# Compression products moved into the second chunk of the last shared projection, item loads re-ordered, and another PSUM bank for four transposes

## What was changed

Three things are changed. (1) Loads: items 0 and 1 stay ahead of in2's first group of raw weights, items 2 to 4 and four small loads go behind it. (2) Slots: items 13, 14, 17, 20, 21, 22 take the late slots in place of 13 to 18, so 15, 16, 18 and 19 go to early slots, as the compression products free them. (3) Order: `blocks` and the compression products move into in2's second chunk, the transposes of the slc keys and the slc scores move later, and the rest of the own work is re-ordered; the late small loads now go ahead of item 20 (before: 16). In block 1, the four transposes of stick-breaking's q and k use the output bank OB in place of the transposition bank TR, those four start one quarter earlier and stand closer together, the moba output products stand two quarters later, and two sliding-window transposes six and four quarters later.

```diff
-FIRST_LATE = 13
-FIRST_LAST = 23
+NEW_SLOT = {**{i: i for i in range(EARLY_SLOTS)}, 13: 7, 14: 8, 17: 9, 20: 10, 21: 11, 22: 12, 23: 13, 24: 14, 25: 15}
...
+def used_before(i):
...
+    return i - sum(j <= i for j in NEW_SLOT)
...
 def slot_of(i):
...
-    if i < FIRST_LATE:
-        return i % EARLY_SLOTS
-    if i < FIRST_LATE + LATE_SLOTS:
-        return i - FIRST_LATE + EARLY_SLOTS
-    if i < FIRST_LAST:
-        return slot_of(i - EARLY_SLOTS - LATE_SLOTS)
-    if i < FIRST_LAST + LAST_SLOTS:
-        return i - FIRST_LAST + EARLY_SLOTS + LATE_SLOTS
-    return slot_of(i - N_SLOTS)
+    return NEW_SLOT[i] if i in NEW_SLOT else slot_of(used_before(i))
...
 def counted(i):
...
 PLAN = {
...
-    "fox": (90, 14, (0, 7, 10), 3, 4, 17), "moba": (152, 12, (0, 3, 9), 3, 4, 15), "swa": (240, 7, (0, 3), 3, 4, 10), "qt_sb": (161, 3),
+    "fox": (90, 14, (0, 7, 10), 3, 4, 17), "moba": (152, 12, (0, 3, 9), 3, 4, 17), "swa": (240, 7, (0, 3), 3, 4, 10), "qt_sb": (160, 2), "qt_swa": (211, 217, 229, 233),
...
     42: [("qt", "cmp", 3)],
-    45: [("qt", "slc", 0), ("blocks",)],
-    48: [("qt", "slc", 1)],
-    52: [("qt", "slc", 2)],
-    54: [("qt", "slc", 3)],
-    57: [("so", "slc", 0)],
-    59: [("so", "slc", 1), ("coef", "slc", 0)],
-    63: [("so", "slc", 2), ("coef", "slc", 1), ("ln_a",), ("so", "slc", 3), ("ms", "ln"), ("coef", "slc", 2)],
-    63.5: [("hidden", 0), ("hidden", 1), ("hidden", 2), ("ln_b",), ("coef", "slc", 3)],
+    43: [("blocks",)],
+    50: [("hidden", 0), ("qt", "slc", 0)],
+    52: [("ln_a",), ("qt", "slc", 1), ("ms", "ln")],
+    53: [("hidden", 1)],
+    55: [("qt", "slc", 2)],
+    56: [("hidden", 2)],
+    58: [("qt", "slc", 3)],
+    60: [("hidden", 3)],
+    63: [("so", "slc", 0)],
+    63.5: [("so", "slc", 1), ("coef", "slc", 0), ("hid_t",), ("so", "slc", 2), ("coef", "slc", 1), ("qt", "win", 0)],
...
 OWN_REST = [
-    ("to", "slc", 0), ("qt", "win", 0), ("to", "slc", 1), ("hidden", 3), ("qt", "win", 1), ("to", "slc", 2), ("hid_t",), ("qt", "win", 2),
-    ("to", "slc", 3), ("cmpkv",), ("qt", "win", 3), ("oo", "slc"), ("so", "win", 0), ("so", "win", 1), ("coef", "win", 0), ("cs",),
-    ("to", "win", 0), ("so", "win", 2), ("coef", "win", 1), ("cs_b",), ("sv",), ("to", "win", 1), ("so", "win", 3), ("coef", "win", 2),
-    ("ct",), ("mt", 0), ("to", "win", 2), ("coef", "win", 3), ("out2", 0), ("to", "win", 3), ("co",), ("oo", "win"), ("xm",), ("gains",),
+    ("so", "slc", 3), ("coef", "slc", 2), ("to", "slc", 0), ("cmpkv",), ("coef", "slc", 3), ("qt", "win", 1), ("to", "slc", 1), ("cs",),
+    ("qt", "win", 2), ("to", "slc", 2), ("cs_b",), ("qt", "win", 3), ("to", "slc", 3), ("ln_b",), ("oo", "slc"), ("so", "win", 0), ("so", "win", 1),
+    ("coef", "win", 0), ("ct",), ("so", "win", 2), ("coef", "win", 1), ("co",), ("to", "win", 0), ("so", "win", 3), ("coef", "win", 2), ("sv",),
+    ("to", "win", 1), ("coef", "win", 3), ("mt", 0), ("to", "win", 2), ("out2", 0), ("to", "win", 3), ("oo", "win"), ("xm",), ("gains",),
...
-            on(start + step * t + lag_b + lag_q, ("qt", name, t))
+            on(PLAN["qt_swa"][t] if name == "swa" else start + step * t + lag_b + lag_q, ("qt", name, t))
...
+        if step[:2] == ("qt", "sb"):
+            return "o"
...
+        def qt_bank(name):
...
+            return (OB, o_in, o_out) if name == "sb" else (TR, tr_in, tr_out)
...
         def high_parts(eng, step):
...
-            eng.wait_ge(tr_in, nth[step] + 1)
+            bank, full, _ = qt_bank(name)
+            eng.wait_ge(full, nth[step] + 1)
...
-                to, src, scale = dst[:, 0, :, P * t:P * t + P], TR[:, 256 * part:256 * part + 256].rearrange("p (j n) -> p j n", j=2), gain_of(name, part)
+                to, src, scale = dst[:, 0, :, P * t:P * t + P], bank[:, 256 * part:256 * part + 256].rearrange("p (j n) -> p j n", j=2), gain_of(name, part)
...
             def load_first_items():
...
+                load_item(0)
+                load_item(1)
...
+            def load_other_items():
...
-                for i in range(EARLY_SLOTS - 2):
+                for i in range(2, EARLY_SLOTS - 2):
                     load_item(i)
...
                 index["in2", 0, 0]: [load_first_items],
+                index["in2", 0, 1]: [load_other_items],
                 index["in2", 1, 0]: [load_next_items, lambda: store_h(0), lambda: store_h(1)],
                 index["in2", 1, 1]: [load_own_bias],
...
-                late = i - FIRST_LATE
-                if i < FIRST_LATE:
-                    wait_used(i - EARLY_SLOTS)
+                late = NEW_SLOT.get(i, 0) - EARLY_SLOTS
+                if i not in NEW_SLOT:
+                    wait_used(used_before(i))
...
-                elif i < FIRST_LAST:
-                    wait_used(i - EARLY_SLOTS - LATE_SLOTS)
-                elif i < FIRST_LAST + LAST_SLOTS:
...
-                    ready, pairs = ((sc_in, "slc"), (sc_in, "win"), (sc_out, "win"))[i - FIRST_LAST]
+                else:
...
+                    ready, pairs = ((sc_in, "slc"), (sc_in, "win"), (sc_out, "win"))[late - LATE_SLOTS]
...
-                else:
-                    wait_used(i - N_SLOTS)
...
                 load_item(i)
...
                 elif what == "qt":
...
-                    wait_tr(step)
+                    bank, full, _ = qt_bank(name)
+                    if name == "sb":
+                        pe.wait_ge(o_out, nth[step])
+                    else:
+                        wait_tr(step)
...
-                        last = pe.transpose(TR[:, P * q:P * q + P], src, ident[:, :])
-                    last.then_inc(tr_in, 1)
+                        last = pe.transpose(bank[:, P * q:P * q + P], src, ident[:, :])
+                    last.then_inc(full, 1)
...
                     if h == 0 and g == 0:
-                        pe.wait_ge(tr_out, nth["qt", "sb", 3] + 1)
+                        pe.wait_ge(o_out, nth["qt", "sb", 3] + 1)
...
                     if (phase, ch) == ("in1", 2):
...
                     if (phase, ch) == ("in1", 5):
-                        act.wait_ge(tr_in, nth["qt", "sb", 3] + 1)
+                        act.wait_ge(o_in, nth["qt", "sb", 3] + 1)
                     if (phase, ch) == ("in1", 6):
...
                     if (phase, ch) == ("in1", 4):
...
                     if (phase, ch) == ("in1", 5):
-                        dve.wait_ge(tr_in, nth["qt", "sb", 3] + 1)
+                        dve.wait_ge(o_in, nth["qt", "sb", 3] + 1)
...
                 elif what == "qt":
...
-                    dve.wait_ge(tr_in, nth[step] + 1)
+                    bank, full, empty = qt_bank(name)
+                    dve.wait_ge(full, nth[step] + 1)
...
-                            last = dve.scalar_tensor_tensor(out=dst[:, 1, :, tok], in0=TR[:, 256 * part:256 * part + 256].rearrange("p (j n) -> p j n", j=2),
+                            last = dve.scalar_tensor_tensor(out=dst[:, 1, :, tok], in0=bank[:, 256 * part:256 * part + 256].rearrange("p (j n) -> p j n", j=2),
...
-                    last.then_inc(tr_out, 1)
+                    last.then_inc(empty, 1)
```

## The computation

```python
# block 1
proj = rms_norm(x, gain) @ w_in                       # "in1", 8 chunks of columns
h = x + concat(gated heads of the four attentions) @ w_out   # "out1", 2 chunks
# block 2
proj = rms_norm(h, g_pre) @ w_in_2   # keys and values of all tokens: "in2", 2 chunks
                                     # q, u, v, gates: own rows only ("oq", "ou", "ov")
kc = gelu(blocks(k_c) @ w1_k) @ w2_k # compressed keys: "blocks", "hidden", "hid_t", "cmpkv"
vc = gelu(blocks(v_c) @ w1_v) @ w2_v
o  = g0*softmax(q kc)vc + g1*softmax(q ks)vs + g2*softmax(q kw)vw   # "cs", "so slc", "so win"
h  = h + rms_norm(concat(o, gelu(u) * (w_s @ layer_norm(gelu(v)))) @ w_out_2)   # "out2"
h  = h + rms_norm((silu(hn @ gate) * (hn @ up)) @ w_down)           # "gu", "down"
```

## Where the time went without the edit

| what | value |
|---|---|
| time before, median of 3 runs | 521.57 us (521.1 to 522.98) |
| profiled execution, its own time | 520.14 us |
| its span, slowest core | 518.3 us (cores 509.9 to 518.3) |
| TensorE busy, of the span | 472.9 us (91%) |
| VectorE, ScalarE, GpSimd busy | 234.0, 214.9, 181.5 us |
| 320 to 330 us: PE busy, granted clock, DMA share | 5.03 us, 0.98, 1.00 |
| 330 to 340 us: PE busy, granted clock, DMA share | 9.58 us, 0.68, 0.73 |
| 390 to 400 us: PE busy, granted clock, DMA share | 8.61 us, 1.00, 0.58 |
| 410 to 420 us: PE busy, granted clock, DMA share | 7.01 us, 0.75, 0.99 |
| 420 to 430 us: PE busy, granted clock, DMA share | 6.19 us, 0.91, 1.00 |
| 430 to 440 us: PE busy, granted clock, DMA share | 7.43 us, 0.66, 0.91 |
| 440 to 450, 450 to 460 us: DMA share | 0.82, 0.77 |
| 460 to 500 us, in tens: DMA share | 1.00, 1.00, 1.02, 1.01 |
| out2's first product, gate-up's first product | 435.6 us, 452.3 us |

### Profiler output for the unedited kernel

How to read it: one execution, slowest core, us unless ns; L and a number is a source line. 1 busy time by engine, 2 the same in 40 slices (tenths; PEclk the granted TensorE clock), 3 DMA queues, 4 the chain that set the end, 5 groups by cost and what they waited for, 6 DMA issues and landing times.

```text
span 518.3 us, 7301 instructions; the slowest of 8 cores (509.9 to 518.3 us)
## 1 busy us (share of the span) xinstructions
PE 472.9 (91%) x2724; PEld 339.4 (65%) x2724; DVE 234.0 (45%) x521; ACT 214.9 (41%) x453; POOL 181.5 (35%) x221
## 2 busy tenths in 40 slices
PE   6989989999987999997999999599998776999995
PEld 5769767788755777775667788498587452533331
DVE  1577735442444279987547631160355544200001
ACT  3743345443443266655376620246523633210010
POOL 3869753465221342754421355254030220000000
PEclk9989999999999999999999999799999977999999
DMA  8723798313020202202200889967774999889993
GB/s 211 228 72 138 142 228 200 121 53 102 11 82 0 82 3 79 81 2 83 81 1 5 216 252 328 358 190 202 247 285 162 254 333 355 302 274 313 324 350 156
DMA packets 38095, 89.47 MB, mean 173 GB/s; under 512 B 9077, under 2 KB 19866, under 8 KB 32684
## 3 DMA queue, kind: packets, MB, share of 16 engines
q1 hardware_dynamic: 37236, 86.82, 53.8%
q10 hardware_dynamic: 600, 1.39, 1.0%
q0 software_dynamic: 224, 0.79, 0.6%
HBM read 86.58 MB, written 4.50 MB: 176 GB/s over the span
## 4 chain that ended last, share of the span: by engine, by line
PE 62%; DMA 14%; DVE 8%; ACT 6%; SPq 4%; issue 3%; POOL 1%; DVEq 0%; ACTq 0%
PE psum L1262 31%; DMA RAW<-in_w_in_dram 5%; PE psum L1739 5%; DMA own_weights<-in_own_weights_dram 5%; PE psum L1438 2%; PE psum L1482 2%; PE psum L1457 2%; PE psum L1408 2%; PE psum L1511 2%; SPq L1125 2%; PE psum L1702 2%; DMA decay_scratch<-fox_c 2%; PE psum L1550 1%; DMA RAW<-in_w_out_dram 1%; PE psum L1764 1%
## 5 line engine op out<-in xcount | busy, mean ns | idle before, releaser
L1262 PE MATMUL psum<-WR,XT 128*128 128x512 f32 (+2 forms) x1140 | 271.2, 385 | 3.1 <-POOL WR L2562 2.2
L1262 PEld LDWEIGHTS psum<-WR,XT 128*128 128x128 f32 x1140 | 200.2, 191 | 38.5 <-POOL WR L2562 3.3
L2562 POOL TENSOR_TENSOR WR<-RAW,WR 128x256 fp32r<-128x256 f32 (+2 forms) x192 | 147.8, 798 | 182.1 <-ACT WR L1803 182.0
L1803 ACT ACTIVATE WR<-RAW 128x512 fp32r<-128x512 f32 (+2 forms) x96 | 54.5, 587 | 54.4 <-DMA RAW<-in_w_in_dram 25.1
L2595 POOL TENSOR_TENSOR own_st<-own_st,st 128x1 f32<-128x1 f32 (+1 forms) x5 | 2.9, 579 | 120.0 <-DVE own_st L2174 95.6
L1739 PE MATMUL psum<-own_weights,X 128*64 128x512 f32 (+1 forms) x192 | 38.8, 559 | 0.1
L1919 ACT ACTIVATE prob<-prob,st 128x256 f32<-128x256 f32 (+3 forms) x48 | 25.2, 527 | 31.9 <-DVE st L2338 23.0
L2595 POOL TENSOR_TENSOR st<-st 128x8 f32<-128x8 f32 (+1 forms) x14 | 23.7, 1696 | 22.7 <-DVE st L2261 19.2
L1739 PEld LDWEIGHTS psum<-own_weights,X 128*64 128x64 f32 x192 | 13.4, 137 | 22.8 <-issue 22.5
L1457 PE MATMUL psum<-ident_sb,prob 128*128 128x128 f32 x108 | 17.8, 279 | 7.9 <-DVE keys_sb L2279 4.3
L1457 PEld LDWEIGHTS psum<-ident_sb,prob 128*128 128x128 f32 x108 | 12.2, 140 | 16.1 <-DVE keys_sb L2279 5.6
(11 more groups left out here) (290 smaller groups left out, 657.4 us busy)
## 6 DMA issues: line engine op xcount, KB each, us to landing
own_weights<-in_own_weights_dram SPq DMA_DIRECT2D x41, 1024.0 KB, 11.1
RAW<-in_w_in_dram SPq DMA_DIRECT2D x7, 1024.0 KB, 6.0
RAW<-in_w_in_dram SPq DMA_DIRECT2D x13, 512.0 KB, 5.1
own_weights<-in_own_weights_dram SPq DMA_DIRECT2D x8, 768.0 KB, 13.9
RAW<-in_w_out_dram SPq DMA_DIRECT2D x4, 1024.0 KB, 6.2
RAW<-in_w_in_dram SPq DMA_DIRECT2D x4, 768.0 KB, 9.9
x_T_raw<-in_x_T_dram SPq DMA_DIRECT2D x8, 256.0 KB, 9.7
x_and_h<-in_x_dram SPq DMA_DIRECT2D x1, 2048.0 KB, 10.9
```

Source lines behind the costliest of these rows:

```text
L1262: last = pe.matmul(outp, stationary(x), moving(y), start=start and n == 0, stop=stop and n == 2)
L1803: act.activation(WR[:, s % RING, 0, 0:w], RAW[:, g % 2, q, 0:w], ACT.Copy).then_inc(w_hi, 1)
L2562: last = pool.tensor_tensor(WR[:, s % RING, 1, lo:hi], RAW[:, g % 2, q, lo:hi], WR[:, s % RING, 0, lo:hi].bitcast(F32), ALU.subtract)
```

## Timing with the edit

The edit saved 1.4% of the run time.

The kernel after takes 514.51 us (median of 4 runs, 513.77 to 516.44), the kernel before 522.28 us beside it; the ratio is 0.9864, 95% interval 0.9824 to 0.9905, or about 7.1 us less. (One run of before, at 534.56 us, was a disturbed one, a slower state that some executions fall into; such runs are left out of all ratios and means.) The profiled execution took 514.55 us, its span is 512.7 us on core 5, and the spans of the eight cores are 506.2 to 512.7 us.

What follows compares the result with a forecast made beforehand. The prediction took TensorE's idle time to set the end and summed 521.6 - 7 (start of in2) - 3.5 (own work) - 0.5 (block 1) = about 510.5; it predicted 511 us, range 506 to 517.5.

Steps and rivals of the forecast that it cites:

- the start of in2: Where in2 begins: raw weights land in 5 to 8 us, ahead of need; 5.4 us idle plus 2 us clock, about 7 saved.
- the own work: Between in2 and out2's first product: compression products (7.4 us) moved ahead of in2's end take their chain off; 3 to 4 us saved.
- block 1: In block 1, the bank change meets a busy TensorE; 0 to 1 us saved.
- The tail: At the kernel's end, on a DMA at a full queue: moves with TensorE's arrival at out2 and gate-up; earlier items alone bring nothing.

## Review

### Why the prediction was right in its total and wrong in its parts

The prediction was 511 us, 506 to 517.5; measured were 514.51 us. The forecast gain of about 11 us was made of 7 (the start of in2, the last projection that all cores share), 3.5 (the own work, what a core computes for its own 64 rows) and 0 to 1 (block 1). The measured 7.1 us are made otherwise.

**The main cause is block 1.** With the part of block 1 alone (four transposes in another PSUM bank, and their and some neighbours' places in the order changed) the kernel took 516.57 us, ratio 0.9893 (0.9853 to 0.9932): 5.6 of the 7.1 us. Before, the transposes of moba's softmax weights and those of stick-breaking's q and k shared one PSUM bank, and TensorE stood idle 5.8 us between 138 and 170 us on every core, 4.3 of them until VectorE had emptied that bank, which takes it four passes (those for the keys 0.41 us each). With the second kind in the output bank the idle time is 1.6 us on every core. That the bank and not the changed order ends these waits is read from the trace, which names those writes as what they waited for; no run changed the bank alone. The step that failed is "block 1's bank change meets a busy TensorE: 0 to 1 us". TensorE is busy 91% of the whole span, and that share hid 5.8 us of waits in 32 us, in the very place that the diff touches; the prediction took no row from there.

**The start of in2: the wait went as forecast, the gain did not stay.** The forecast was 5.4 us of idle time and 2 us of clock, since fewer megabytes stand ahead of the raw weights. The wait of 2.9 to 5.4 us on the raw weights did go on all cores, and the 12 products behind it took 2.74 us and not 5.07. The step that failed is that nothing was put down for what now stands behind the delayed loads: five items (1 MB each of the weights for the own rows) are ahead of the two stores of h and of the gather of each core's own rows, and TensorE waits 1.5 to 4.6 us for those rows (3.3 in the mean). On the slowest core that wait begins at 338.5 us, where the old one began at 325, and the mean clock is 0.83 from 340 to 350 us, in which it ends. The load order alone gave a ratio of 1.000 (0.9968 to 1.0032). The cause is shown by the run that held two of the items back until the gathered rows had landed: no wait, a clock of 1.00 from 340 to 350 us, and 509.97 us, 4.5 us less than the kernel after. Moving the stores ahead of the items was not enough (515.39 us): in the mean of the cores the wait for the stores fell by 4.3 us, and the gather took 9.3 us to land where it had taken 4.5. The Trainium skill, "DMA: Bandwidth & Descriptors", section "Issuing engines are not separate DMA queues", says that transfers started by different engines run on the same 16 DMA engines and interleave. The trace agrees: the gather was issued by GpSimd and the items by SyncE, and its landing still took 4.8 us longer. The prediction also took the slowest core's 5.39 us for all; the mean of the cores was 3.8.

**The own work: nothing, where 3 to 4 us were forecast.** With the order and the slots of before put back the kernel took 513.55 us (0.9857), not more than the 514.51 of the kernel after; the mean of the eight cores' spans was 507.5 us against 508.6. From the first compression transposes to gate-up's first product the kernels before and after both take 76.1 us in the mean of the cores, and the one with the old order put back 74.3. The chain behind the compression products did get shorter, as forecast: from the first window scores to gate-up it is 24.3 us where it was 30.5. The step that failed is that the stretch ahead of it would give back what left it. In2's second half grew by 7.2 us, and from in2's end to the first window scores it is 21.5 us where it was 22.5, though 7.4 us of compression products had left that stretch. Two more scores and the compressed scores, which had stood elsewhere, came into it, and TensorE's waits in it grew from 4.5 to 6.9 us in the mean. The longest is one of 3.22 us in which VectorE empties in2's last banks, takes a score's minimum and copies the compressed values, all in one queue; after it the granted clock on the slowest core is 0.50 from 405 to 420 us, that is 1.2 GHz. The Trainium skill, "TensorE: Matmul & The Clock Gate", section "HAM oscillation — how this bites in real kernels", describes waits between groups of products that leave the next group at the low clock. The trace agrees: the clock is 0.50 from 405 us, behind the wait of 3.22 us that ends at 404.5 us. How much of the loss is the clock and how much VectorE's queue stays open. With the gap filled by idle products the clock from 405 to 410 us rose to 1.00, two waits for VectorE grew from 0.86 and 0.38 to 1.29 and 2.48 us, and the time was 515.12 us; but the filler was 3.0 us too long and the stretch grew by only 1.2 us, so that a filler of the right length may still gain.

**The tail moved as forecast.** It ends on a load of weights that lands 25.95 us after its issue (24.19 before), at a full DMA queue, but from gate-up's first product to the end it is 66.7 us before and 66.6 after, in the mean: what reaches gate-up reaches the end, and items that land earlier bring nothing of their own.

So the total came within range by luck: one part was forecast about 5 us too small and the other two together about 9 us too large.

### What to carry to other kernels

Look at the stretch of every part of a diff before giving it a price: a busy share of 91% over the whole span said nothing of one PSUM bank that two kinds of work shared, and that bank was held for the four passes that empty it of the slower kind. When loads are moved back in a queue to let one transfer through, list everything that now stands behind them, stores and gathers included, and follow it to its first reader; here the wait went where the bytes went, from the raw weights to the stores and then to the gather, and it ended only when two items were held back until the gathered rows had landed. Before moving independent work from behind a phase into it, look at what is left behind and what that waits for: here the moved 7.4 us came back as longer waits, other work and a slower clock.

### What the runs showed of the hardware

- A gather of own rows landed in 4.3 to 4.6 us on the eight cores of the kernel after, and in 8.8 to 9.7 us when 2 MB of another engine's loads were issued shortly ahead of it; in the run that held those loads back it landed in 4.5 to 5.7 us.
- TensorE's waits in block 1 are the same on all cores to 0.1 us (5.8 before, 1.6 after), while those on DMA at in2's start differ from 2.9 to 5.4 us between the cores of one execution. The spans of the cores spread with the latter: with block 1 alone the cores ended between 500.7 and 514.6 us, and the slowest is the one that waited 6.08 us, the fastest the one that waited 1.73 us.
- Idle products put into a wait raised the granted clock behind it, from 405 to 410 us, from 0.50 to 1.00 on core 5. They ran 3.0 us longer than the wait, and the stretch to out2's first product grew by 1.2 us.
